# Fox attention: stationary values, two heads side by side in the array's columns, probabilities normalised before their turn

## The edit

`fox_attention` replaces `attention("fox")` on the three engines. The values become the stationary operand, 64 columns for each head; head 0 of a pair writes PSUM partitions 0 to 63 and head 1 partitions 64 to 127, and the turned probabilities move (96 or 128 columns). The result is feature-major. DVE inverts a unit's row sums and multiplies the probabilities in SBUF before PE turns them. The copy of the turned probabilities moves from DVE to ACT and gets four buffers. The output's division on DVE (`f_o`) and its eight turns on PE go. The product of units u and u + 1 is issued together, at step u + 4; before the last pair come the gate products. The two blocks accumulate in two PSUM banks.

```diff
-            def fox_pv(u, pt, bank):
-                qb, hd = u // FOX_HEADS, u % FOX_HEADS
-                rows = ROWS[qb]
+            def fox_pv(u):
+                g, pair = u // FOX_HEADS, u % FOX_HEADS // 2
+                rows = ROWS[g]
                 blocks = score_width("fox", u) // P
                 for b in range(blocks):
-                    ins = mm(ps[0:rows, bank, hd * 64:hd * 64 + 64], pt[:, b * P:b * P + rows],
-                             fv[:, b, hd * 64:hd * 64 + 64], start=b == 0, stop=b == blocks - 1, skip_group_check=True)
+                    for e in range(2):
+                        hd = 2 * pair + e
+                        ins = mm(ps[64 * e:64 * e + 64, FOX_BANK[g], pair * P:pair * P + rows],
+                                 fv[:, b, hd * 64:hd * 64 + 64], fox_turned_probs(u + e)[:, b * P:b * P + rows],
+                                 start=b == 0, stop=b == blocks - 1, skip_group_check=True)
                 return ins
+            # PE
+            def fox_attention():
+                units = ATT["fox"][1]
+                for s in range(units + 4):
+                    if s < units:
+                        if s >= 3:
+                            pe.wait_ge(probs, s - 2)
+                        fox_scores(s, S_BANK[s % 3]).then_inc(scores, 1)
+                    if beside("fox", s):
+                        product_beside(beside("fox", s))
+                    u = s - 2
+                    if 0 <= u < units:
+                        ...
+                        pe.wait_ge(probs_scaled, u + 1)
+                        if u >= 2:
+                            pe.wait_ge(turned_copied, u - 1)
+                        for b in range(score_width("fox", u) // P):
+                            ins = nc.tensor.transpose(ps[:, PT_BANK[u % 2], b * P:b * P + rows],
+                                                      f_p[0:rows, u % 3, b * P:(b + 1) * P], ident[0:rows, 0:rows])
+                        ins.then_inc(probs_turned, 1)
+                    u = s - PV_STEP - 1
+                    if 0 <= u < units and u % 2 == 0:
+                        if u == units - 2:
+                            gate_products()
+                        pe.wait_ge(turned_copied, u + 2)
+                        fox_pv(u).then_inc(pv_done, 2)
             def turned_bank_free(b):
-                if (OUT0["gla_v"] + b) % 4 == OT_BANK:
-                    pe.wait_ge(out_lo, len(QB))
+                if (OUT0["gla_v"] + b) % 4 in FOX_BANK:
+                    pe.wait_ge(out_lo, FOX_BANK.index((OUT0["gla_v"] + b) % 4) + 1)
+            # ACT, for each step: the exponential of unit s (as before), then the copy of unit u = s - 2
+                        act.wait_ge(probs_turned, u + 1)
+                        if u >= 4:
+                            act.wait_ge(pv_done, u // 2 * 2 - 2)
+                        ...
+                        A_(turned_p(fox_turned_probs(u)), turned_p(ps[:, PT_BANK[u % 2], :]), ACT.Copy)\
+                            .then_inc(turned_copied, 1)
+            # DVE, for each step: the maximum of unit s (as before), then the scaling of unit u = s - 1
+                        rs = row_sum[0:rows, g, u % 8:u % 8 + 1]
+                        dve.wait_ge(probs, u + 1)
+                        me.link(V.reciprocal(rs, rs))
+                        V.tensor_scalar(f_p[0:rows, u % 3, 0:n], f_p[0:rows, u % 3, 0:n], rs, None, ALU.mult)\
+                            .then_inc(probs_scaled, 1)
```

More of the change, by code:

```diff
@@ L427, in build @@
         gate_r = a2("gate_r", [P, CTX], F32R)
-        f_o = a2("f_o", [P, 2, BANK])
+        f_pt_more = a2("f_pt_more", [P, 2, BANK])
         sel, _ = place("sel", [P, FOX_HEADS, P], F32, area1 + 4 * (4 * WIN + 4 * CTX))
@@ L565, in o_bank, with fox_turned_probs @@
             return O_BANK[g % 2] if kind == "x" else O_BANK[0]
+        FOX_BANK = (O_BANK[0], OT_BANK)
+        def fox_turned_probs(u):
+            return f_pt[:, u % 4, :] if u % 4 < 2 else f_pt_more[:, u % 2, :]
         def ot_bank(kind, g):
@@ L573, in turned @@
             rows = ROWS[block_of(kind, g) if kind == "x" else g]
-            return ps[:, ot_bank(kind, g), :].rearrange("p (c q) -> p c q", c=4)[:, :, 0:rows]
+            bank = ot_bank(kind, g) if kind == "x" else FOX_BANK[g]
+            return ps[:, bank, :].rearrange("p (c q) -> p c q", c=4)[:, :, 0:rows]
         def band_out(half):
@@ L661, in build @@
         pv_done = sem("pv_done")
+        probs_scaled = sem("probs_scaled")
         out_scaled = sem("out_scaled")
@@ L1055, in attention @@
                 g0 = ATT_G0[kind]
-                probs_at, pt_at, o_at = {"fox": (f_p, f_pt, f_o), "x": (x_p, x_pt, x_o)}[kind]
+                probs_at, pt_at, o_at = x_p, x_pt, x_o
                 for s in range(units + PV_STEP + 3):
@@ L1062, in attention @@
                         scores_of(s, S_BANK[(u0 + s) % 3]).then_inc(scores, 1)
-                    if beside(kind, s):
-                        product_beside(beside(kind, s))
                     v = s - 2
@@ L1068, in attention @@
                         rows = ROWS[block_of(kind, v)]
-                        if kind == "fox" and v == 0:
-                            pe.wait_ge(fv_read, TB - 1)
                         pe.wait_ge(probs, u + 1)
@@ L1084, in attention @@
                         pe.wait_ge(turned_copied, u + 1)
-                        free = g - 1 if kind == "x" else g
+                        free = g - 1 - g0
                         if v % per == 0 and free >= 1:
@@ L1095, in attention @@
                             drain()
-                        pe.wait_ge(out_scaled, g + 1)
-                        split = g - 1 if kind == "x" else g
+                        pe.wait_ge(out_scaled, g - g0 + 1)
+                        split = g - 1
                         if split >= 1:
@@ new lines, in fox_attention @@
+            def fox_attention():
[9 more added lines that the diff above has]
+                    if 0 <= u < units:
+                        rows = ROWS[u // FOX_HEADS]
+                        if u == 0:
+                            pe.wait_ge(fv_read, TB - 1)
+                        pe.wait_ge(probs_scaled, u + 1)
[11 more added lines that the diff above has]
+                        fox_pv(u).then_inc(pv_done, 2)
@@ L1145, in gate_products @@
                     mm(ps[:, 4 + p, :], w_gate[low, p * P:(p + 1) * P], glr[low, :], start=True, stop=True).then_inc(g_z, 1)
-            attention("fox", fox_scores, fox_pv, drain=gate_products)
+            fox_attention()
             def turned_bank_free(b):
-                if (OUT0["gla_v"] + b) % 4 == OT_BANK:
-                    pe.wait_ge(out_lo, len(QB))
+                if (OUT0["gla_v"] + b) % 4 in FOX_BANK:
+                    pe.wait_ge(out_lo, FOX_BANK.index((OUT0["gla_v"] + b) % 4) + 1)
             by_token("gla_v", a_hi, a_lo, 2, TB, GLA_HEADS * GLA_DV, first_order=(0, 2, 3, 1), bank_free=turned_bank_free)
@@ L1676, in attention @@
                 g0 = ATT_G0[kind]
-                probs_at = {"fox": f_p, "x": x_p}[kind]
+                probs_at = x_p
                 for s in range(units + PV_STEP + 3):
-                    place = beside(kind, s)
-                    if place and place[2] == 0:
-                        split_hi(TILE0[place[0]] + place[1] + HI_AHEAD)
                     if s < units:
@@ L1685, in attention @@
                         rows = ROWS[block_of(kind, s)]
-                        parts = [(0, score_width(kind, s), s % 8)] if kind == "fox" else [(0, MEM, 0), (MEM, 2 * MEM, 1)]
+                        parts = [(0, MEM, 0), (MEM, 2 * MEM, 1)]
                         act.wait_ge(max_ready, u + 1)
@@ L1690, in attention @@
                             act.wait_ge(probs_turned, u - 2)
-                        if s % per == 0 and g >= 4:
-                            act.wait_ge(out_scaled, g - 3)
                         for a, b, j in parts:
@@ L1700, in attention @@
                         g = g0 + v // per
-                        act.wait_ge(out_turned, g + 1)
+                        act.wait_ge(out_turned, g - g0 + 1)
                         A_(group_place(kind, g - g0, h_hi), turned(kind, g - g0), ACT.Copy).then_inc(out_hi, 1)
@@ L1707, in _, with fox_attention @@
             act.wait_ge(x_kept, 1)
-            attention("fox")
+            def fox_attention():
+                units = ATT["fox"][1]
+                for s in range(units + 4):
+                    place = beside("fox", s)
+                    if place and place[2] == 0:
+                        split_hi(TILE0[place[0]] + place[1] + HI_AHEAD)
+                    if s < units:
+                        g, rows, n = s // FOX_HEADS, ROWS[s // FOX_HEADS], score_width("fox", s)
+                        act.wait_ge(max_ready, s + 1)
+                        if s >= 3:
+                            act.wait_ge(probs_turned, s - 2)
```

(59 more changed lines are left out.)

## What the kernel has to compute

```python
# parallel_mixer
fq = rms_norm(fq.reshape(B, S, FOX_HEADS, FOX_HEAD_DIM), fox_q_norm_g)
fk = rms_norm(fk.reshape(B, S, FOX_HEADS, FOX_HEAD_DIM), fox_k_norm_g)
log_f = jax.nn.log_sigmoid((ff + fox_b_f).astype(jnp.float32))
fox_out = fox_attention(fq, fk, fv, log_f).reshape(B, S, FOX_WIDTH)
# fox_attention: softmax over causal keys of q.k plus a decay made of sums of log_f, times v
...
return jnp.concatenate([fox_out, gla_out], axis=-1) @ w_out
```

## The kernel as it stood

| | before |
|---|---|
| median of 3 runs (range) | 858.01 us (855.5 to 858.07) |
| the profiled execution: its own time, its span | 855.9 us, 854.1 us on core 7 |
| spans of the eight cores | 847.1 to 854.1 us |
| PE busy, share of span | 828.5 us, 97% |
| DVE, ACT busy | 564.7 us (66%), 444.2 us (52%) |
| 104 to 112 us: busy of 8 us | PE 8.00, DVE 4.97, ACT 3.17 |
| 120 to 128 us: busy of 8 us | PE 8.00, DVE 4.28, ACT 2.34 |
| granted PE clock, 132 to 135 and 135 to 138 us | 0.80 and 0.63; 1.00 ahead of it and behind |
| chain that ended last | PE 88%, DVE 4%, ACT 2%, DMA 1% |

### One profiled run, no edit

How to read it: one execution, slowest core, us unless ns; L and a number is a source line. 1 busy time by engine, 2 the same in 40 slices (tenths; PEclk the granted TensorE clock), 3 DMA queues, 4 the chain that set the end, 5 groups by cost and what they waited for, 6 DMA issues and landing times.

```text
span 854.1 us, 14421 instructions; the slowest of 8 cores (847.1 to 854.1 us)
## 1 busy us (share of the span) xinstructions
PE 828.5 (97%) x5698; PEld 712.5 (83%) x5698; DVE 564.7 (66%) x1010; ACT 444.2 (52%) x829; POOL 13.4 (2%) x18
## 2 busy tenths in 40 slices
PE   9999999999999899999999999889999999999997
PEld 5977778899889799999999888679999999864345
DVE  4846465867867688998988776178888877650001
ACT  5664333454756366644656654377666665431221
POOL 0300020000000000000000000000000000000000
PEclk9999999999999999999999999989999999998999
DMA  8944801336755077776776557237999977589994
GB/s 257 262 141 129 129 27 50 101 124 176 209 162 175 12 193 194 205 229 203 213 210 214 161 161 210 86 99 237 327 315 328 330 249 223 192 312 326 325 329 168
DMA packets 57378, 170.65 MB, mean 200 GB/s; under 512 B 7088, under 2 KB 17920, under 8 KB 57312
## 3 DMA queue, kind: packets, MB, share of 16 engines
q1 hardware_dynamic: 56256, 166.38, 62.5%
q0 software_dynamic: 1056, 3.36, 2.7%
HBM read 165.43 MB, written 1.84 MB: 196 GB/s over the span
## 4 chain that ended last, share of the span: by engine, by line
PE 88%; DVE 4%; SPq 3%; ACT 2%; issue 2%; DMA 1%; DVEq 0%; ACTq 0%
PE ps L800 31%; PE ps L802 14%; PE ps L890 9%; PE ps L792 4%; PE ps L794 4%; PE ps L793 4%; PE ps L861 3%; PE ps L863 3%; PE ps L862 3%; SPq L743 2%; PE ps L1337 2%; PE ps L1014 1%; PE ps L974 1%; PE ps L1134 1%; DVE w_lo L1984 1%
## 5 line engine op out<-in xcount | busy, mean ns | idle before, releaser
L1984 DVE TENSOR_TENSOR w_lo<-raw,w_hi 128x1024 fp32r<-128x1024 f32 x171 | 207.4, 1219 | 19.4 <-ACT w_hi L1492 17.6
L1492 ACT ACTIVATE w_hi<-raw 128x1024 fp32r<-128x1024 f32 x171 | 178.4, 1049 | 57.9 <-PE ps L863 17.9
L800 PE MATMUL ps<-h_x,w_hi 128*128 128x448 f32 (+1 forms) x624 | 194.8, 376 | 6.6 <-DVE h_x L2484 4.0
L802 PE MATMUL ps<-h_x,w_lo 128*128 128x224 f32 (+1 forms) x624 | 163.5, 262 | 0.0
L800 PE MATMUL ps<-a_x,w_hi 128*128 128x448 f32 x448 | 143.1, 378 | 1.7 <-DVE w_lo L1984 1.1
L800 PEld LDWEIGHTS ps<-h_x,w_hi 128*128 128x128 f32 x624 | 118.4, 190 | 15.3 <-issue 5.4
L802 PEld LDWEIGHTS ps<-h_x,w_lo 128*128 128x128 f32 x624 | 120.7, 193 | 0.0
L802 PE MATMUL ps<-a_x,w_lo 128*128 128x224 f32 x448 | 118.0, 263 | 0.0
L800 PE MATMUL ps<-mid_x,w_hi 128*128 128x384 f32 x352 | 102.5, 364 | 0.9 <-DVE mid_x L2017 0.9
L800 PEld LDWEIGHTS ps<-a_x,w_hi 128*128 128x128 f32 x448 | 84.0, 187 | 10.3 <-DVE w_lo L1984 2.4
L802 PE MATMUL ps<-mid_x,w_lo 128*128 128x192 f32 x352 | 88.5, 251 | 0.0
(11 more groups left out here) (324 smaller groups left out, 1237.0 us busy)
## 6 DMA issues: line engine op xcount, KB each, us to landing
raw<-in_weights SPq DMA_DIRECT2D x189, 512.0 KB, 4.6
raw_more<-in_weights SPq DMA_DIRECT2D x40, 512.0 KB, 12.7
raw_last<-in_weights SPq DMA_DIRECT2D x25, 512.0 KB, 14.9
raw_token<-in_weights SPq DMA_DIRECT2D x16, 512.0 KB, 15.0
raw_const<-in_weights SPq DMA_DIRECT2D x10, 512.0 KB, 17.6
h<-in_weights SPq DMA_DIRECT2D x10, 512.0 KB, 18.8
raw_hidden<-in_weights SPq DMA_DIRECT2D x8, 512.0 KB, 14.0
raw_ends<-in_weights SPq DMA_DIRECT2D x5, 512.0 KB, 18.6
```

The costliest lines, as they stand in the source:

```text
L800: mm(ps[:, o % 4, 0:2 * n].rearrange("p (a n) -> p a n", a=2), w_hi[:, t % RING, s], both(k), start=first, stop=False, skip_group_check=True)
L802: return mm(ps[:, o % 4, 0:n], w_lo[:, t % RING, s], x_hi[:, k, c0:c0 + n], start=False, stop=last, skip_group_check=True)
L1492: A_(like_raw(t, w_hi[:, t % RING, :]), raw_tile(t), ACT.Copy).then_inc(w_hi_ready, 1)
L1984: V.tensor_tensor(like_raw(t, w_lo[:, t % RING, :]), raw_tile(t), like_raw(t, f32(w_hi[:, t % RING, :])), ALU.subtract)\
```

## A guess before measuring

PE was taken to bound the Fox units: 4.9 us saved on the value product plus 0.34 + 1.04 us of output turns made 6.3 us, less 1 us for waits left 5.3 us, giving 852.8 us, range 850.0 to 857.0.

## Measured

The kernel needs nearly the same time, 0.4% less.

| | before | after |
|---|---|---|
| median of 6 runs (range) | 857.22 us (855.5 to 858.07) | 853.73 us (852.11 to 854.21) |
| ratio, 95% interval | | 0.996 [0.9946, 0.9975] |
| the profiled execution: its own time, its span | 855.9 us, 854.1 us on core 7 | 852.86 us, 851.1 us on core 6 |
| PE, DVE, ACT busy | 828.5, 564.7, 444.2 us | 824.1, 565.1, 450.3 us |

The kernel is 3.5 us faster (0.40%), 0.9 us short of the forecast and inside its range.

What follows compares the result with a forecast made beforehand.

Steps and rivals of the forecast that it cites:

- PE bounds the stretch, and the work behind moves up by what is saved: Fox units: PE busy 8.00 of 8 us, so its instructions set the sum; work behind moves up 5.3 us.
- Two heads at a time halve the product's 10.6 us, to 5.3 us: Value product on PE, 3.84 + 6.72 = 10.6 us: two heads in separate column halves overlap, taking half.
- The ends of the eight groups cost 0.4 us: Value product's eight groups: their ends add 0.4 us to half the present 10.6 us, leaving 4.9 us saved.
- The output's turns save 0.34 + 1.04 us: PE: the eight turns of the attention output go, saving 0.34 + 1.04 us.
- 6.3 us off PE: PE in the Fox units: 4.9 us from the product and the output's eight turns together, before waits.
- DVE and ACT have room; I allow 1 us for waits: DVE trades one operation for another, ACT gains 11 us in idle time; 1 us for waits at start and weight splits.
- Forecast 852.8 us: Whole kernel: 852.8 us, range 850.0 to 857.0; chance of faster by over 0.3% 0.75.
- The strongest way to be slower, half a microsecond's wait in every unit: PE's turns wait on DVE's scaling in every unit, 8 us against 6.3 saved, giving 860 us; slower by over 0.3%: 0.09.

## Looking back

### Why the prediction held, and which terms were off

The time fell by 3.5 us where 5.3 us was forecast. It came within 0.9 us of the forecast time in part because the kernel before was measured at 857.22 us with six runs, 0.8 us below the 858.01 us that the forecast started from.

The main cause of the 3.5 us is the overlap of two heads in the two column halves of the array. It is measured on one stretch of each trace, the "Fox stretch": from ACT's first copy of the values, at about 89 us, to PE's first turn behind the projection `gla_v`, the same work in every kernel. Shown: with the order of the product's instructions alone changed, so that neighbours share a half, its groups took 0.86 and 1.51 us instead of 0.65 and 1.02, the Fox stretch grew by 2.8 us on every core (62.8 to 65.55 us), and the kernel took 855.59 us against 853.62 us with the pairs interleaved (both with GpSimd's addition to the band bias moved out of the stretch); the first is 0.9998 [0.9982, 1.0013] of the kernel before. The alternation also changes the place in PSUM from one neighbour to the next, and no run separates the two. But in the same stretch a full-width instruction that moves 128 columns of float32 takes 109 ns (the turns, 0.44 us for four), and alternating ones took 64 ns (1.02 / 16) each, less than the moving of one takes; that fits only neighbours that are in the array at the same time. The Trainium skill (TensorEngine Tiling (Array Packing), Key Properties) says that different tiles can load and multiply in parallel. The trace agrees, at 54 ns (0.65 / 12) and 64 ns an instruction.

The kernel before needs one number of its own: its Fox stretch at full clock and without waits, 66.6 us. On core 7 it was 68.2 us, PE waited for nothing at the addition, and the clock fell to 0.50 for 3.4 us; the rows of that time cost 1.6 us more than their like at full clock (0.45 us on the output's turns, 1.1 us on the first six instructions of `gla_v`). Two other ways give the same. With the gate products issued last, cores that differ in such a fall alone differ by 1.6 us. And on core 6 of the kernel before, which had no fall, PE waited 0.2 us for DVE, and the two products behind the wait took 0.72 and 0.95 us instead of 0.48 and 0.84: 67.1 us less these 0.5 us is 66.6 again.

Point by point:

- *PE bounds the stretch, and the work behind moves up by what is saved.* Right. What follows the Fox stretch took 690.3 to 696.5 us before and 690.6 to 696.4 after.
- *Two heads at a time halve the product's 10.6 us, to 5.3 us.* The mechanism was right, the size too large. The groups take 4 x 0.65 + 4 x 1.02 = 6.7 us: 54 and 64 ns an instruction, where half of 80 and 105 ns is 40 and 53. In the chain of waits that saves 4.1 us (10.8 to 6.7 us; the last two units of the kernel before took 1.89 us and not 2 x 0.84). Of this, 2.8 us is the alternation (9.5 to 6.7 us) and 1.3 us is there with one head behind the other too.
- *The ends of the eight groups cost 0.4 us.* They cost 1.2 us, in the instructions next to the product. The decay's instruction right behind a product took 0.20 to 0.29 us before and 0.35 to 0.43 after, at six places, 0.9 us; the first instruction of `gla_v` 0.23 and 0.43; the turns ahead of the gate products 0.44 and 0.58. The kernel with one head behind the other has the same 0.35 to 0.43 us, so it is not the alternation. Whether it is the 96 or 128 columns that the product now moves instead of 64, or the change between full width and a column half, is open. These two terms are the largest miss: the forecast had 4.9 us saved on the product, and it was 4.1 - 1.2 = 2.9 us.
- *The output's turns save 0.34 + 1.04 us.* Right that they go, but 1.04 us was read at a clock of 0.50: the last four took 0.59 us on a core at full clock, so they save 0.9 us. The fall of the clock there was in the table and I did not price it.
- *6.3 us off PE.* At full clock and without waits it was 4.1 - 1.2 + 0.9, about 3.9 us: the Fox stretch went from 66.6 us to 62.75 us.
- *DVE and ACT have room; I allow 1 us for waits.* Too small by 0.6 us, and in the wrong place. With all scalings left out the stretch was 62.8 us, and it was 62.8 us too with the scalings kept and only GpSimd's 3.5 us addition moved away. So DVE's extra work cost nothing, and one scaling of sixteen cost 1.6 us on seven cores: it started inside that addition, took 2.89 us instead of 0.49, and PE waited. On core 0 it cost 4.2 us (67.0 against 62.8), since PE waited 2.4 us and the granted clock then fell to 0.50. The forecast put its waits on weight splits and never looked at GpSimd.
- *Forecast 852.8 us.* Measured 853.73. At full clock the change saved 3.9 us and the stall took 1.6 of them, 2.3 us instead of 5.3. Another 2.1 us came from outside the forecast: the median core of the kernel before had 68.7 us and not 66.6, because the clock fell to 0.50 on six of eight cores, 1.6 us each, and six had waited 0.2 to 1.2 us for DVE; on seven cores of the kernel after the clock stayed whole. Together that is the 4.35 us by which the stretch of the median core fell, up to rounding; the time, which is the slowest core's, fell by 3.5 us. That the forecast time came out so near is in good part luck.
- *The strongest way to be slower, half a microsecond's wait in every unit.* It did not come: with every scaling left out only the wait beside the addition went.

The stall was in the kernel before as well, where it fell on other work. Its core 5, GpSimd and DVE, start us and us:

```profile
108.32 3.48 POOL L1970 TENSOR_TENSOR bias<-bias,before 128x1536 f32<-128x1536 f32 x1 [5.24 <-DMA bias<-band_bias]
```

```profile
108.39 4.49 DVE L1984 TENSOR_TENSOR w_lo<-raw,w_hi 128x1024 fp32r<-128x1024 f32 x1
...
113.40 0.44 DVE L2252 COPY f_pt<-ps 128x288 f32<-128x288 f32 x1
```

There the weight split was held, 4.49 us instead of 1.21, and PE waited 1.2 us on that core, 0.2 to 0.8 us on five others, and not at all on cores 1 and 7; on core 7 the split had started 0.01 us ahead of the addition, and DVE then only worked out of PSUM. The change put a DVE operation on SBUF alone into every unit, so that one was hit on all eight cores. The Trainium skill (SBUF — State Buffer, SBUF: two separate sides) calls the port pair that DVE and GpSimd share an exclusive lock: of a GpSimd operation and a DVE operation in a 2-port mode (or with two SBUF inputs, if GpSimd's reads SBUF), the one that starts first holds it for the whole instruction, and the other one blocks. The traces agree: the split, the sum of squares (3.14 us instead of 0.38) and the scaling each ended behind the addition, by no more than its own usual length, and operations with an input in PSUM went on at their usual length.

What stays open is what makes the clock fall behind the last units of the kernel before; on core 7 no wait of PE for another engine stood ahead of it. With the gate products issued behind the last product instead of ahead of it six of eight cores kept a clock of 1.00, so their place alone does not do it. The falls near 112 us go with the stall: behind waits of 1.8 to 2.4 us on PE the clock fell, on six cores, behind waits of 1.1 to 1.4 us it did not, and with the addition or the scalings gone from there it fell on none of 32 core traces. But the length of the wait does not decide it by itself: at the addition's new place, behind waits of 2.1 us, the clock fell on 3 of 18 cores (below, core 6 of the kernel with the addition moved, columns as in the windows views above; core 4 of the same execution, with the same wait, kept 1.00):

```profile
314.00:316.00 2.00, 1.46 (x8) 1.42 (x9) 1.92 (x4) 0.45 (x1) 0.00 (x0) 0.96 0.02 6
316.00:318.00 2.00, 2.00 (x9) 1.87 (x8) 0.37 (x1) 1.58 (x3) 0.00 (x0) 0.50 0.54 135
```

### What to carry to other kernels

When a product has only 64 output columns a head, place two heads in the two column halves and issue them alternately. The alternation paid 2.8 of the 4.1 us of product time saved here; an ideal half of the old product would have been 5.3 us. Price such overlap by a measured row of the same width, take rows of one clock level only, and price the rows next to the product too: they gave back 1.2 us. Before DVE gets a new SBUF-to-SBUF operation in a tight chain, look at what GpSimd does in that stretch on all cores. Moving the GpSimd operation moved the stall here, from a wait of 1.4 us on PE to one of 2.1 us; a place where DVE only reads PSUM, as on core 7 of the kernel before, had none.

### What the runs showed that was not expected

- An exclusive wait between DVE and GpSimd: DVE operations of 0.4 to 1.2 us took 2.9 to 4.5 us, before and after the change. Which one waits can hang on less than 0.1 us (cores 5 and 7 above): GpSimd's addition is 3.5 us where it runs alone or goes first, and 3.8 to 4.9 us on the eight cores of these two kernels where DVE was at work first and kept it waiting.
- Between cores of one execution of the kernel before, the same stretch took 67.1 to 69.7 us, from falls of the granted clock to 0.50 of 3.4 us each and from that wait.
- Two instructions of one head followed by two of the other, neighbours in different halves, run at 54 ns (96 columns) and 64 ns (128 columns); with one change of half in a whole group they run at 72 ns (0.86 / 12) and 94 ns (1.51 / 16).
- The instructions right behind such a product are 0.14 to 0.20 us longer than behind the old one, in either order of the heads.
